# Lengths of q and k as logarithms in the gate exponents, and the gates ahead of the output-gate projection

**Profiler page.** The page is one execution under the profiler, slowest core; times in us unless marked ns, Lnnn a source line. Parts: engine busy times, 40 slices in busy tenths (PEclk is TensorE's granted clock), DMA queues, the critical chain, the costliest instruction groups (busy, mean ns, idle before and its releaser), DMA issues. The chain is left out here.

```text
span 2581.0 us, 42724 instructions
## 1 busy us (share of the span) xinstructions
PE 2109.1 (82%) x17078; PEld 1869.0 (72%) x17078; DVE 1679.0 (65%) x2786; ACT 936.9 (36%) x1379; POOL 145.2 (6%) x128
## 2 busy tenths in 40 slices
PE   5839669988556997897697786789976899999997
PEld 2839359977446996773677685789965677899996
DVE  2572768876776885673225566368999777666665
ACT  1300533423243342322223353344456333444443
POOL 1000000000000000530001050000000000000000
PEclk9965889998868999996769998899999999999998
DMA  5717158847024880411000001457700666555554
GB/s 181 277 30 172 35 221 323 306 159 276 21 99 164 319 316 27 138 58 65 3 1 5 4 1 75 172 179 230 218 27 3 213 214 220 206 181 194 181 194 140
DMA packets 167341, 377.55 MB, mean 146 GB/s; under 512 B 12521, under 2 KB 111593, under 8 KB 154985
## 3 DMA queue, kind: packets, MB, share of 16 engines
q1 hardware_dynamic: 157794, 365.48, 41.6%
q10 hardware_dynamic: 9360, 9.44, 1.0%
HBM read 363.87 MB, written 11.01 MB: 145 GB/s over the span
## 5 line engine op out<-in xcount | busy, mean ns | idle before, releaser
L1136 DVE TENSOR_TENSOR experts_v_lo<-experts_v,experts_v_hi 128x1024 fp32r<-128x1024 f32 x128 | 156.9, 1225 | 97.5 <-ACT experts_v_hi L1110 97.0
L1084 PE MATMUL experts_py<-experts_v_hi,experts_c_hi 128*128 128x512 f32 x512 | 204.3, 399 | 17.8 <-DVE experts_v_lo L1136 17.4
L1291 PE MATMUL ffn_pa<-all_h_hi,ffn_u_hi 128*128 128x256 f32 x704 | 198.9, 283 | 21.5 <-DVE ffn_u_lo L1350 21.5
L1110 ACT CAST experts_v_hi<-experts_v 128x1024 fp32r<-128x1024 f32 x128 | 134.3, 1049 | 220.5 <-PE experts_py L1088 110.7
L1085 PE MATMUL experts_py<-experts_v_lo,experts_c_hi 128*128 128x512 f32 x512 | 201.3, 393 | 0.0
L1292 PE MATMUL ffn_pa<-all_h_lo,ffn_u_hi 128*128 128x256 f32 x704 | 198.3, 282 | 0.0
L1293 PE MATMUL ffn_pa<-all_h_hi,ffn_u_lo 128*128 128x256 f32 x704 | 198.3, 282 | 0.0
L1088 PE MATMUL experts_py<-experts_v_hi,experts_c_lo 128*128 128x512 f32 x512 | 158.4, 391 | 0.0
L2752 PE MATMUL route_pa<-all_h_hi,route_u_hi 128*128 128x256 f32 x512 | 146.6, 286 | 8.8 <-DVE route_u_lo L2637 8.8
L1291 PEld LDWEIGHTS ffn_pa<-all_h_hi,ffn_u_hi 128*128 128x128 f32 x704 | 134.5, 191 | 23.5 <-DVE ffn_u_lo L1350 21.9
L1070 PE MATMUL experts_pa<-all_h_hi,experts_u_hi 128*128 128x256 f32 x512 | 145.3, 284 | 2.0 <-DVE experts_u_lo L1131 2.0
(11 more groups left out here) (576 smaller groups left out, 6006.9 us busy)
## 6 DMA issues: line engine op xcount, KB each, us to landing
experts_v<-in_peer_v SPq DMA_DIRECT2D x128, 512.0 KB, 3.4
ffn_u<-in_ffn_columns SPq DMA_DIRECT2D x44, 1024.0 KB, 7.8
ffn_ada_w<-in_ada_w SPq DMA_DIRECT2D x36, 1024.0 KB, 5.6
route_u<-in_peer_u SPq DMA_DIRECT2D x64, 512.0 KB, 3.7
experts_u<-in_peer_u SPq DMA_DIRECT2D x64, 512.0 KB, 4.5
ffn_v<-in_ffn_rows SPq DMA_DIRECT2D x44, 512.0 KB, 8.3
proj_ada_w<-in_ada_w SPq DMA_DIRECT2D x12, 1024.0 KB, 5.7
proj_w<-in_diff_w_in SPq DMA_DIRECT2D x12, 1024.0 KB, 6.2
```

What stands on the lines that cost most here:

```text
L1084: pe.matmul(py[:, 2 * t + n, :], c_hi[:, b, part], v_hi[:, b, cols], start=start, stop=False)
L1136: dve.tensor_tensor(v_lo[:, i % 2, :], v[:, i % 2, :], v_hi[:, i % 2, :].bitcast(F32), ALU.subtract).then_inc(v_split, 1)
L1291: pe.matmul(out, u_hi[:, b, cols], h_hi[:, c, :], start=(c == 0), stop=False)
```

**Timings so far.**

| | before |
|---|---|
| time, median of 3 runs | 2582.27 us (2579.41 to 2587.47) |
| the profiled execution's own time | 2582.78 us |
| its span | 2581.0 us |
| PE / VectorE / ScalarE / GpSimd busy | 82% / 65% / 36% / 6% |
| mean granted clock of TensorE | 0.897 |
| the stages from `dnunit` to `dnrec` | 387 us, from 1168 to 1555 us of the span |

**Reference program.**

```python
q = _l2norm(qkv[0]) * (DN_HEAD_DIM ** -0.5)
k = _l2norm(qkv[1])
beta = sigmoid(ba[0])
g = -exp(a_log) * softplus(ba[1] + dt_bias)
...
G = cumsum(g)                               # within a chunk
dmat = exp(where(incl, G_i - G_j, -inf))
kb = k * beta
a = where(strict, (kb @ k.T) * dmat, 0)
t = _unit_lower_inverse(a)                  # (I + a)^-1
u = t @ (v * beta);  w = t @ (kb * exp(G))
kd = k * exp(G_last - G);  gl = exp(G_last)
qa = (q @ k.T) * dmat;  qg = q * exp(G)
# scan over the chunks
v_new = u - w @ s
o = qg @ s + qa @ v_new
s = s * gl + kd.T @ v_new
# context first, from s = 0; its last s starts the tokens
y = (rmsnorm(o_f + o_b) * silu(gate)) @ w_out
```

**Modification.** The stage `dnunit` is gone; q and k stay at their raw lengths. The gates stage sums the squares of q (ScalarE squares, 16 matmuls with one column) and of k (VectorE, from token rows), takes their logarithms, and adds -1/2 of them to the exponents, so that the lengths enter through `k_scale`, `q_scale`, `exp_rest` and the rows of exponents. It stands ahead of the gate projection, and v and k are turned in one stage. In `dnmat` the rows are 128 partitions instead of 32, the selectors are copies of the identity instead of made on GpSimd, and Gram products are issued one unit ahead. In `dninv` a running sum is multiplied by I + power instead of multiplied and added to, the powers have one buffer instead of two, and GpSimd has no part. In `dnrec` the first four jobs skip the product with a state of zero, the last four the update of a state that nobody reads, and nothing is zeroed.

```diff
-def delta_unit(nc, k, q_t, k_t):
...
+def delta_gates(nc, k, ins, h_t, q_t, k_tok, dg):
...
 tensor:
             last.then_inc(product, 1)
+            pe.wait_ge(q_squared, 1)
+            for t in range(TT):
+                for h in range(DN_HEADS):
+                    at = t * DN_HEADS + h
+                    last = pe.matmul(pq[:, at:at + 1], square_q[:, h, t * P:(t + 1) * P], k["ones"][:, 0:1], start=True,
+                                     stop=True)
+            last.then_inc(q_summed, 1)
             pe.wait_ge(g_ready, 1)
...
+            for n, (t, v) in enumerate(turns):
+                last = pe.transpose(pr[:, n // 4, n % 4 * P:(n % 4 + 1) * P],
...
 scalar:
+            act.activation(square_q[:], q_t, ACT.Square).then_inc(q_squared, 1)
...
+            act.wait_ge(q_summed, 1)
+            act.activation(log_q[:].rearrange("p t h -> p (t h)"), pq[:, 0:TT * DN_HEADS], ACT.Ln, bias=eps[:, 1:2],
+                           scale=float(P)).then_inc(norm_logged, 1)
+            act.wait_ge(k_summed, TILES)
+            act.activation(sum_k[:], sum_k[:], ACT.Ln, bias=eps[:, 0:1]).then_inc(norm_logged, 1)
             act.wait_ge(one_plus, 1)
             act.activation(e[:], e[:], ACT.Ln).then_inc(logged, 1)
...
 vector:
+            for t in range(TILES):
+                sq = square_k[:, t % 2]
+                step(dve.tensor_tensor(sq, k_tok[:, t], k_tok[:, t], ALU.mult))
+                dve.tensor_reduce(sum_k[:, t], sq.rearrange("p (h d) -> p h d", h=DN_HEADS), AX.X, ALU.add
+                                  ).then_inc(k_summed, 1)
...
 def delta_matrices(nc, k, dg, q_t, k_t, at_m, qd):
-        @block.gpsimd
-            pool.memset(wide[:], 1.0).then_inc(sel_made, 1)
...
+            gram(0)
+            gram(1)
+            pe.wait_ge(mask_ready, 3)
...
+                if u >= 1 and u + 1 < len(units) and j == (done_by[u - 1] + done_by[u]) // 2:
+                    gram(u + 1)
...
+            dve.tensor_copy(sel[:], pick[:].unsqueeze(2).broadcast_to([P, DH, P])).then_inc(sel_ready, 1)
...
 def delta_inverse(nc, k, at_m):
 tensor, square:
-                    both(xy_ready[d], 5 * g + step)
+                pe.wait_ge(copied[d], 11 * g + 1 + 2 * step)
+                if step:
+                    pe.wait_ge(yi_ready[d], 10 * g + 2 * step)
...
 tensor, turn:
+                    for h in range(DN_HEADS):
+                        last = pe.transpose(pxy[:, d, h // 4, h % 4 * P:(h % 4 + 1) * P], m[:, h, :], k["ident"][:])
...
-        @block.gpsimd
...
 scalar:
+                    act.copy(xy[:, d, 0:4], powers(d)[:, 0:4]).then_inc(copied[d], 1)
+                    act.wait_ge(yi_ready[d], 10 * g + 2 * phase + 1)
+                    act.copy(xy[:, d, 4:8], powers(d)[:, 4:8]).then_inc(copied[d], 1)
 vector:
+                    for n, heads in enumerate((slice(4, 8), slice(0, 4))):
+                        if n and phase < levels - 1:
+                            dve.wait_ge(copied[d], 11 * g + 2 + 2 * phase)
+                        dve.tensor_tensor(yi[:, d, (phase + 1) % 2, heads, :], powers(d)[:, heads, 1, :],
+                                          eye[:].unsqueeze(1).broadcast_to([P, 4, BLK]), ALU.add
                                           ).then_inc(yi_ready[d], 1)
+                    if phase:
                         dve.wait_ge(applied[d], 5 * g + phase)
+                        dve.tensor_copy(s[:, d].rearrange("p (m h) n -> p m h n", m=2), sums(d)
+                                        ).then_inc(s_ready[d], 1)
...
 def delta_recurrence(nc, k, dg, q_t, k_t, k_tok, v_tok, inv_t, qd, o):
+    FIRST, LAST = 4, n_jobs - 4
...
-                if i < n_jobs:
+                if FIRST <= i < n_jobs:
                     recall(i)
...
+                if i < LAST:
...
-            pool.memset(state[:], 0.0).then_inc(zeroed, 1)
-            pool.memset(o, 0.0).then_inc(zeroed, 1)
...
 def delta_layer(nc, k, ins, mod, modc, free):
-                turn_back(nc, k, "dnv", v_t, v_tok)
-                delta_unit(nc, k, q_t, k_t)
+                k_tok = free[:, 0:TILES * D].rearrange("p (t d) -> p t d", t=TILES)
+                turn_back(nc, k, "dnv", [(v_t, v_tok), (k_halves, k_tok)])
+                delta_gates(nc, k, ins, h_t, q_t, k_tok, dg)
                 project(nc, k, "dngp", h_t[:, :, 0:S], chunked(ins["dn_w_gate"], D), out=gate)
-                delta_gates(nc, k, ins, h_t, dg)
-            k_tok = free[:, 0:TILES * D].rearrange("p (t d) -> p t d", t=TILES)
-            turn_back(nc, k, "dnk", k_halves, k_tok)
```

More of the change, by code:

```diff
@@ L1789, in delta_gates @@
-def delta_gates(nc, k, ins, h_t, dg):
-    beta, g_sum, exp_g, exp_rest, exp_last, rows = (dg[n] for n in (
-        "beta", "g_sum", "exp_g", "exp_rest", "exp_last", "rows"))
+def delta_gates(nc, k, ins, h_t, q_t, k_tok, dg):
+    beta, k_scale, q_scale, exp_rest, exp_last, rows = (dg[n] for n in (
+        "beta", "k_scale", "q_scale", "exp_rest", "exp_last", "rows"))
     wide = [P, TILES, DH]
@@ L1801, in delta_gates @@
         low_b = st.sb("low_b", wide)
-        sums_to_go = st.sb("sums_to_go", [P, TILES, 2, DH])
-        parts = st.sb("parts", [P, TILES, 2, 2, DH], F32R)
+        eps = st.sb("eps", [P, 2])
+        square_q = st.sb("square_q", [P, DN_HEADS, S])
+        square_k = st.sb("square_k", [P, 2, D])
+        sum_k = st.sb("sum_k", [P, TILES, DN_HEADS])
+        log_q = st.sb("log_q", [P, TT, DN_HEADS])
+        len_k = st.sb("len_k", wide)
+        len_q = st.sb("len_q", [P, TT, DH])
+        to_go = st.sb("to_go", [P, TILES, 3, DH])
+        parts = st.sb("parts", [P, TILES, 3, P // DH, DH], F32R)
+        zero = st.sb("zero", [P, 1])
         pba = st.ps("pba", [P, CW])
+        pq = st.ps("pq", [P, CW])
         pg = st.ps("pg", [P, CW])
         pl = st.ps("pl", [P, CW])
[L1807 to L1811, removed]
+        pr = st.ps("pr", [P, 3, CW])
+        loaded, made, product, q_squared, q_summed, k_summed, neg_abs, exp_abs, one_plus, logged, norm_logged, g_ready, \
+            sums, zeroed, go_ready, hi_ready, parts_ready, turned, rest_ready, exps, dve_done = (st.sem(n) for n in (
+                "loaded", "made", "product", "q_squared", "q_summed", "k_summed", "neg_abs", "exp_abs", "one_plus",
+                "logged", "norm_logged", "g_ready", "sums", "zeroed", "go_ready", "hi_ready", "parts_ready", "turned",
+                "rest_ready", "exps", "dve_done"))
+        turns = [(t, v) for t in range(TILES) for v in range(3 if t < TT else 2)]
         block = st.block()
@@ L1835, in _ @@
                       stop=True).then_inc(sums, 1)
[L1836 to L1841, removed]
+            pe.wait_ge(parts_ready, 2)
+            for n, (t, v) in enumerate(turns):
+                last = pe.transpose(pr[:, n // 4, n % 4 * P:(n % 4 + 1) * P],
+                                    parts[:, t, v].rearrange("p a n -> p (a n)").bitcast(F32), k["ident"][:])
             last.then_inc(turned, 1)
@@ L1845, in _ @@
         def _(act):
+            act.activation(square_q[:], q_t, ACT.Square).then_inc(q_squared, 1)
+            act.copy(zero[:], k["ident"][:, 0:1]).then_inc(zeroed, 1)
+            act.wait_ge(zeroed, 1)
+            act.activation(parts[:].rearrange("p t v a n -> p (t v a n)"), zero[:].broadcast_to([P, TILES * 3 * P]),
+                           ACT.Copy, scale=0.0).then_inc(zeroed, 1)
             act.wait_ge(loaded, 48)
@@ L1850, in _ @@
             act.activation(e[:], e[:], ACT.Exp).then_inc(exp_abs, 1)
+            act.wait_ge(made, 2)
+            act.wait_ge(q_summed, 1)
[3 more added lines that the diff above has]
+            act.activation(sum_k[:], sum_k[:], ACT.Ln, bias=eps[:, 0:1]).then_inc(norm_logged, 1)
             act.wait_ge(one_plus, 1)
             act.activation(e[:], e[:], ACT.Ln).then_inc(logged, 1)
-            act.wait_ge(both_ready, 2)
-            act.copy(parts[:, :, :, 0, :], sums_to_go[:]).then_inc(hi_ready, 1)
+            act.wait_ge(zeroed, 2)
+            act.wait_ge(go_ready, 2)
+            act.copy(parts[:, :, 0:2, 0, :], to_go[:, :, 0:2, :]).then_inc(hi_ready, 1)
+            act.wait_ge(go_ready, 3)
+            act.copy(parts[:, 0:TT, 2, 0, :], to_go[:, 0:TT, 2, :]).then_inc(hi_ready, 1)
+            act.activation(k_scale[:], to_go[:, :, 1, :], ACT.Exp).then_inc(exps, 1)
+            act.activation(q_scale[:], to_go[:, 0:TT, 2, :], ACT.Exp).then_inc(exps, 1)
             act.wait_ge(rest_ready, 1)
-            for v in (exp_g, exp_rest, exp_last):
-                act.activation(v[:], v[:], ACT.Exp).then_inc(exps, 1)
+            act.activation(exp_last[:].rearrange("p t n -> p (t n)"), pl[:, 0:TILES * DH], ACT.Exp).then_inc(exps, 1)
+            act.activation(exp_rest[:], exp_rest[:], ACT.Exp).then_inc(exps, 1)
         @block.vector
@@ L1881, in _ @@
                                      ALU.mult).then_inc(g_ready, 1)
+            dve.wait_ge(norm_logged, 2)
+            step(dve.tensor_tensor(low_b[:], low_b[:], e[:, :, 0:DH], ALU.subtract))
```

(224 more changed lines are left out.)

167 lines of the change are left out of this document (49 added, 118 removed).

**Forecast.** Barrier-closed stages running one after another on the single core, DMA almost idle, were taken to set the time; -41 + 10 - 1.5 - 8 + 3 - 15 = -52 us gave 2530 us, between 2511 and 2548.

**Effect.** New time over old: 0.9659, so faster.

The changed kernel takes 2496.38 us against 2583.45 us, a ratio of 0.9659 (95% interval 0.9635 to 0.9683): 87 us less. One of its four runs took 3505.59 us at a mean clock of 0.55; the median counts that run and the ratio does not, and the other three lie between 2493.36 and 2498.52 us. All of the gain lies in the delta layer; the part behind the recurrence lasts 1026.1 us before and 1028.1 us after.

A forecast was written before the change was run, and what follows sets the result against it.

The forecast's parts named there:

- the inverse: Inverse stage, 139.2 us before: same number of small products, each next squaring released after two chained copies, not two parallel: +3 us.
- the recurrence: Recurrence stage: the wait for zeroed buffers goes and four recalls and four state updates are skipped: together -15 us.
- The unit stage: Separate stage between two barriers that brought q and k to unit length: removed whole, -41 us.
- The gates: Gates stage, 30.7 us before: takes over the norms of q and k and should take some 41 us, +10.
- The 16 added matmuls: In the gates stage, matmuls summing q's squares, not hidden because ScalarE's logarithms wait for them: 16 x 0.43 = 7 us.
- the ten transposes and the wider copy: In the gates stage: ten full transposes for eight narrow, about 2.5 us more; wider copy of rows, about 1 us.
- The matrices: Matrices stage: new selector is a copy and the first Gram products run under it: -8 us.
- the wait for the selectors: Start of the matrices stage: VectorE waits 6.92 us for a selector GpSimd builds; its removal was priced within -8 us.
- VectorE's wait of 8.18 us for the zeroed buffers: In the recurrence, ahead of VectorE's first work: forecast to go whole, part of -15 us.
- the skipped products: In the recurrence: four recalls and four state updates of four products each, 0.9 us each, part of -15 us.

**Why the prediction was wrong: the direction held, the size did not.**

The forecast was 2530 us, in a range of 2511 to 2548; the kernel takes 2496.38 us. Of the 34 us that it missed by, 24 us lie in one term; the inverse adds 10 us, and the recurrence takes 5 us back.

**The unit stage, forecast -41: right.** Taking it away gave -41.5 us. Run again in the changed kernel it takes 42.1 us, and each stage behind it stays within 2 us of its length without it; together they are 3.9 us shorter, so that this one run took 38 us longer in all (2534.62 against 2496.38 us).

**The gates, forecast +10; +6.3.** The 16 added matmuls take 6.97 us, as forecast. But the ten transposes and the wider copy cost about 1 us together, not the 3.5 us that the forecast gave them. And PE's wait behind these products, for the chain of exponentials and logarithms on VectorE and ScalarE, is 2.71 us instead of 4.29 us, as part of that chain now runs under the added matmuls.

**The matrices, forecast -8; -32.0. This is the step that failed.** The forecast took away the wait for the selectors and let each job keep its old length, as if TensorE were simply busy. It was not: the kernel before alternates one mask product over 128 rows with four products over 32 rows, 24 times, and each change of rows has a price that the busy row does not show. First, a gap: 1.09 us for a job of one wide and four narrow products against 0.70 us with all five at 128 rows, at the same clock, 24 x 0.39 = 9 us. Second, the clock: in this alternation it fell to 1.2 GHz (0.52 over the last 25.3 us) while PE read as busy for 94% of the time. Padding the rows with zeros to 128 takes away both. In the kernel before, alone, it took the stage from 65.7 to 40.9 us and the kernel from 2589.39 to 2563.27 us; undone in the changed kernel, it took the stage from 33.8 to 54.5 us and the kernel to 2517.56 us. The selector wait itself came out near its forecast: the full change, which also takes that wait away and issues the Gram products ahead, shortened the stage from the 40.9 us with padding alone to 33.8 us, 7 us for the forecast 8.

Whether the changes of rows cost this, or the narrow products as such, was tried with 32 rows and two jobs issued together, which has half as many changes. Two jobs then took 1.79 us at full clock, 2 x 0.70 + 0.39, so the gap belongs to the change to 32 rows and back. The stage took 38.7 us instead of 54.5 us, and the clock was 0.87 on average instead of 0.66, with the same narrow products at full clock for the first 20 us. Twelve gaps fewer are 12 x 0.39 = 5 us of these 16 us; the other 11 us, by this estimate, go with the clock. So the clock depends on how often the rows change, as far as one profiled run shows; as it still stood at 1.2 GHz for 10 us, whether the narrowness has a part in it stays open.

The Trainium skill, TensorEngine Tiling (Array Packing), Key Properties, says that changing the tiling mode, and not just the tile, drains TensorE. The trace agrees, if going from 128 rows to 32 is such a change: the weight load of the first narrow product stands idle for 0.25 us in a job at full clock, and shows no wait there with all products at 128 rows. The Trainium skill, TensorE: Matmul & The Clock Gate, What's actually happening, ties the clock to how busy PE has been. Here the profile's busy time alone does not tell it: 12.00 us busy of 12.00 us stand beside a clock of 0.73 with 32 rows and a change in every job, and beside 1.00 with the jobs in pairs.

**The inverse, forecast +3; -7.5.** The reason given was that each next squaring now waits for two chained copies instead of two parallel ones. That wait is there, but small: over the whole stage PE waits 3.5 us for the second copy in the changed kernel, and waited 2.2 us for the parallel copies in the kernel before. What fell is idle time of PE for which the profile shows no releaser ("issue"). PE's idle time (line, releaser: us in total, times, longest) over 83 us of the kernel before, squaring and applying (L2077, L2078, L2097):

```profile
PE dninv_psum L2097 <- issue: 8.1, 8, 1.5
PE dninv_pxy L2077 <- issue: 6.1, 5, 1.4
PE dninv_pxy L2078 <- issue: 4.2, 4, 1.2
```

and over 75 us of the changed one (L2038, L2039, L2049):

```profile
PE dninv_pxy L2039 <- issue: 1.8, 5, 0.6
PE dninv_psum L2049 <- issue: 1.8, 5, 0.5
PE dninv_pxy L2038 <- issue: 1.1, 2, 0.7
```

18.4 us became 4.7 us. Over the whole stage, with all releasers, PE's idle time ahead of squaring and applying fell from 27.5 to 13.1 us, while that ahead of the stage's other products (transposes and off-diagonal blocks) rose from 9.6 to 15.3 us and its busy time by 1.4 us: together the 7.5 us. With the old inverse put back alone the stage took 139.3 us and the kernel 2503.51 us, so the gain belongs to the new form; which of its parts brings it was not tried.

**The recurrence, forecast -15; -10.1.** The forecast booked VectorE's wait of 8.18 us for the zeroed buffers as gone whole, and the skipped products besides. PE's rows tell what was gained. Its first product waited 7.25 us for the zeroing before and now waits 2.37 us for ScalarE's weighted v; over the stage its idle time (length less busy time) fell from 8.95 to 4.55 us, so 4.4 us and not 8.2. Its busy time fell from 59.55 to 53.75 us, 5.8 us for the eight skipped groups of four products, of 0.89 us each at full clock, as more of the rest now run before the clock is up: 25 records in the first 8 us, at a clock of 0.50, where before 16 records did. This was read from the trace and not tried by a run.

**The place of the gates stage** hardly counts: with it behind the projection again the kernel took 2500.48 us, with a ratio to before of 0.9658 against 0.9659.

The main causes of the 87 us, then, are the stage of unit lengths that is gone (41.5 us) and the matrices stage (32.0 us), whose gain comes for the greater part from padding 32 rows to 128: 25 us of the stage when done alone, 21 us when undone alone.

**What to carry to other kernels.**

Look at the row counts of neighbouring matmuls before trusting a busy TensorE: a chain that alternates 128-row and 32-row products paid 0.39 us here for each change and back, and lost the clock, so pad the narrow operands with zeros to the full height, or group the narrow products. When a stage's granted clock reads 0.5 to 0.7 although PE is busy, cost its products at both levels before pricing a change there. A stage that stands alone between barriers and is taken away gives close to its whole length, here 41.5 us.

**What the runs showed of the hardware that was not expected.**

- Four products over 32 rows and one over 128 rows took 1.09 us at full clock; the same five over 128 rows, 96 of them zeros in four of the products, took 0.70 us.
- Two such jobs at 32 rows, with their two wide products first and their eight narrow ones behind, took 1.79 us at full clock: 0.39 us above 2 x 0.70, as much as one job alone.
- With PE busy for 12.00 of 12.00 us, the granted clock was 0.73 where the row count changed in every job, and 1.00 where the same products came in pairs of jobs; later in the stage the pairs, too, ran at 1.2 GHz for some 10 us.
- With all products over 128 rows, the matrices stage reached full clock even from a cold start: with the gates directly ahead of it, 0.69 in its first 6 us and 1.00 in the 29.4 us after.
